# A weight ring of five raw and five rounded buffers in a fused transformer kernel, with the end of its first attention reordered

## The chip, the cores and the metric

The kernel runs on one core of a Trainium2 chip, as one program. The metric is the device time of that program in microseconds (us), median of several executions. The core has TensorE (PE in the profile: matrix products), VectorE (DVE), ScalarE (ACT), GpSimd (POOL) and SyncE (SP), whose queue here issues the weight transfers. The engines run their own instruction streams in order and meet only at semaphores.

## The reference

One call computes two transformer blocks over a sequence of 256 tokens with 1024 channels, batch 1, everything in float32:

```python
cond = silu(c)
for i in range(2):                      # i = 0: NSA, i = 1: MoBA
    shift, scale, gate = split(cond @ ada_w[i] + ada_b[i], 3)
    h = rms_norm(x, norm_g[i]) * (1 + scale) + shift
    x = x + gate * mixer_i(h)           # mixer: (attention(h @ w_in) * silu(z)) @ w_out
x = x + 0.5 * swiglu(rms_norm(x), w_gate, w_up, w_down)        # hidden 2816
x = x + mixed(MLA heads, FoX heads of rms_norm(x) @ w_in) @ w_o
x = x + 0.5 * swiglu(rms_norm(x), ...)
```

NSA is an attention with three branches: one over compressed keys and values (blocks of 32 tokens through a small gelu network whose first matrix is `cmp_w1`), one over selected blocks, one over a window. `ada_w` (twice 1024 x 3072) is the conditioning matrix; it meets a single vector and gives shift, scale and gate. All other weights meet all 256 tokens.

## The kernel before

Weights are the large operand, nearly all of the 161 MB that are read. They are packed in the order of their use into **units** of 128 partitions by at most 1024 float32 (512 KB), some 300 of them, and `unit_list` (L59) fixes that order. SyncE's `fetch(u)` (at L2629) brings unit `u` into `raw[u % NRAW]`, called `w_raw0`, `w_raw1`, ... in the profile. It goes strictly in order, and before each transfer it waits until the unit that held this buffer has been finished with. Who finishes a unit depends on its kind:

- A **split unit** (products with all tokens). ScalarE copies it rounded into `w_hi` (`rounds`, L1105), VectorE subtracts (`rests`, L1673) and writes the rest, rounded, into `w_lo`; TensorE then uses both parts (lines 506, 518, 865), so that float32 accuracy is kept with its faster format. The raw buffer is free when VectorE is done. `w_hi` and `w_lo` have `NSPLIT` buffers each, free when TensorE has streamed them.
- A **conditioning unit** (`ada`). From the NSA gate columns on, ScalarE scales its rows in place by the conditioning vector (L1109, `w_raw<-w_raw,cond`, two instructions a unit, the first unit of a chunk into `ada_acc`) and GpSimd adds them to `ada_acc` (L2548). The raw buffer is free after GpSimd's second sum. The first chunks, at the start, are summed by VectorE or taken by TensorE directly from `w_raw`.
- A **compression unit** (`cmp_w1`), which TensorE reads raw (L613); free after that.

`rounds(u)` and `rests(u)` walk through all units up to `u` plus a look-ahead, 3 units for ScalarE and 2 for VectorE, and skip those that are no split units. In the loops over the NSA gate columns (`nsa_z0`, `nsa_z1`) and the second compression the look-ahead of ScalarE is written out as 4. In the gate columns the units alternate, one gate unit and one conditioning unit, so that unit `u + 4` there is the gate unit after next:

```python
for j, u in enumerate(of["nsa_z0"]):
    rounds(u, 4)
    ...
    scale_chunk(4, j)      # ScalarE scales conditioning unit u + 1
```

The program runs through: conditioning and norm, compressed keys, selection keys, queries with the first compression, queries, second compression, values, NSA gate columns (115 to 146 us), first attention by pairs of heads, NSA's output products (`nsa_out0`, `nsa_out1`), then residual and norm of block two and its first column products (`moba_q0`), MoBA with its own gate columns and conditioning units, the feed-forward network, the mixer, the second feed-forward network. In the gate columns TensorE's stream also holds filling products (L654, L656, L659: maxima of scores), whose results VectorE reduces (L1814), from one set of banks.

At the end of the first attention the output products work on `o`, in float32 parts `o_hi` and `o_lo`. A product by column half, unit and token tile is `tile_products`. The two token tiles `t` of the residual are gated (`half_gated`), added, squared, normed (`tile_mean`), turned by TensorE (`tile_turns`), modulated (`tile_modulate`, four `kp` a tile, scale and shift of the conditioning), rounded (ScalarE) and subtracted (VectorE), and then `moba_q0` can start on that tile.

## Time and profile before

| | us |
|---|---|
| median of 3 executions | 893.62 |
| lowest, highest | 893.41, 893.8 |
| profiled execution, own time | 895.99 |
| profiled execution, span | 894.2 |
| PE busy | 868.4 |
| DVE busy | 612.5 |
| ACT busy | 494.7 |
| POOL busy | 174.6 |

The span is the stretch from the first to the last instruction that the profile shows; own time less span is what lies around it, 1.8 us here, and the profiled execution took 2.4 us more than the median. The profile's page gives busy times, a coarse picture in 40 slices and a list of groups; views of the trace give the waits of an engine, its timeline, or its busy time in a window. An idle time stands in square brackets in a timeline, with the instruction that ended it. ScalarE shows 226.5 us of idle time ahead of the `w_hi` copies, 121.1 us of it ended by TensorE's L518: there it waits for a free `w_hi` buffer.

### The profile page before, as it was taken

What the parts mean: (1) busy time and instruction counts of PE and PEld (TensorE: products, weight loads), DVE (VectorE), ACT (ScalarE), POOL (GpSimd) and SP (SyncE); (2) the same over time, 40 slices, a digit from 0 to 9 for tenths busy, and PEclk for the clock granted to TensorE, in tenths of its full rate; (3) what the DMA queues carried; (4) which work ended last, traced back from release to release, by engine and by line L of the source; (5) the groups of instructions that cost most, each with busy time, mean ns of one, the idle gap of its engine ahead of it and who ended that gap; (6) DMA issues with size and microseconds to landing.
All of it is one profiled execution on the core that took longest, in us unless ns stands there. A gap on an engine that the chain in (4) does not pass through costs nothing.

```text
span 894.2 us, 14775 instructions
## 1 busy us (share of the span) xinstructions
PE 868.4 (97%) x5801; PEld 790.8 (88%) x5801; DVE 612.5 (68%) x976; ACT 494.7 (55%) x780; POOL 174.6 (20%) x189
## 2 busy tenths in 40 slices
PE   3899999999999999999999999999999999999998
PEld 3788899988688889999998888899999899999886
DVE  5875678877877687666665546597668666666552
ACT  3543768555657656544444546677765654444431
POOL 1016345565054520000000004271000000000000
PEclk9999999999999999999999999999999999999999
DMA  9966646456572665666666556553345566666650
GB/s 354 361 203 220 212 147 208 142 162 192 165 240 90 191 198 155 202 200 198 197 192 194 166 155 200 145 162 118 99 139 171 181 195 188 186 188 183 207 176 24
DMA packets 45844, 163.38 MB, mean 183 GB/s; under 512 B 5200, under 2 KB 5584, under 8 KB 45776
## 3 DMA queue, kind: packets, MB, share of 16 engines
q1 hardware_dynamic: 45776, 162.44, 57.4%
q8 instruction: 47, 0.77, 0.3%
q14 instruction: 21, 0.17, 0.1%
HBM read 161.37 MB, written 1.05 MB: 182 GB/s over the span
## 4 chain that ended last, share of the span: by engine, by line
PE 88%; DVE 5%; ACT 3%; DMA 2%; issue 1%; SPq 0%; POOL 0%; DVEq 0%; ACTq 0%
PE bank L518 36%; PE bank L506 34%; PE bank L533 3%; PE bank L703 2%; PE bank L865 2%; PE bank L680 2%; DVE w_lo L1673 1%; DMA x<-in_x 1%; PE bank L705 1%; PE bank L656 1%; DMA w_raw<-in_weights 1%; PE bank L613 1%; PE bank L684 1%; PE bank L759 1%; PE bank L707 1%
## 5 line engine op out<-in xcount | busy, mean ns | idle before, releaser
L1105 ACT ACTIVATE w_hi<-w_raw 128x1024 fp32r<-128x1024 f32 (+2 forms) x249 | 259.5, 1049 | 226.5 <-PE bank L518 121.1
L1673 DVE TENSOR_TENSOR w_lo<-w_raw,w_hi 128x1024 fp32r<-128x1024 f32 (+2 forms) x249 | 301.4, 1221 | 77.5 <-ACT w_hi L1105 76.9
L518 PE MATMUL bank<-h_hi,w_hi 128*128 128x256 f32 x904 | 254.6, 282 | 0.0
L518 PE MATMUL bank<-h_lo,w_hi 128*128 128x256 f32 x904 | 251.8, 279 | 0.0
L518 PE MATMUL bank<-h_hi,w_lo 128*128 128x256 f32 x904 | 251.8, 279 | 0.0
L518 PEld LDWEIGHTS bank<-h_lo,w_hi 128*128 128x128 f32 x904 | 171.4, 190 | 0.5 <-issue 0.2
L518 PEld LDWEIGHTS bank<-h_hi,w_hi 128*128 128x128 f32 x904 | 169.9, 188 | 1.0 <-issue 0.5
L518 PEld LDWEIGHTS bank<-h_hi,w_lo 128*128 128x128 f32 x904 | 169.8, 188 | 0.0
L506 PE MATMUL bank<-w_hi,h_hi 128*128 128x512 f32 (+1 forms) x240 | 96.5, 402 | 2.6 <-DVE w_lo L1673 1.9
L2548 POOL TENSOR_TENSOR ada_acc<-ada_acc,w_raw 128x512 f32<-128x512 f32 x56 | 82.2, 1468 | 68.3 <-ACT w_raw L1109 63.2
L506 PE MATMUL bank<-w_lo,h_hi 128*128 128x512 f32 (+1 forms) x240 | 94.0, 392 | 0.0
L506 PE MATMUL bank<-w_hi,h_lo 128*128 128x512 f32 (+1 forms) x240 | 74.2, 391 | 0.4 <-DVE h_lo L1705 0.4
L506 PE MATMUL bank<-w_hi,a_hi 128*128 128x512 f32 x176 | 68.6, 390 | 0.0
L506 PE MATMUL bank<-w_lo,a_hi 128*128 128x512 f32 x176 | 68.5, 389 | 0.0
L2304 DVE TENSOR_TENSOR act<-bank,rs_row 128x512 f32<-128x512 f32 x22 | 15.2, 692 | 66.9 <-PE bank L518 66.9
L506 PEld LDWEIGHTS bank<-w_hi,h_hi 128*128 128x128 f32 x240 | 45.7, 191 | 12.4 <-issue 3.6
L506 PEld LDWEIGHTS bank<-w_hi,h_lo 128*128 128x128 f32 x240 | 45.5, 191 | 10.4 <-DVE h_lo L1705 0.9
L506 PE MATMUL bank<-w_hi,a_lo 128*128 128x512 f32 x176 | 54.2, 389 | 0.0
L506 PEld LDWEIGHTS bank<-w_lo,h_hi 128*128 128x128 f32 x240 | 45.8, 191 | 8.5
L506 PEld LDWEIGHTS bank<-w_hi,a_lo 128*128 128x128 f32 x176 | 33.0, 188 | 6.9
L506 PEld LDWEIGHTS bank<-w_lo,a_hi 128*128 128x128 f32 x176 | 33.1, 188 | 6.8
L506 PEld LDWEIGHTS bank<-w_hi,a_hi 128*128 128x128 f32 x176 | 33.0, 188 | 6.7
(321 smaller groups left out, 1404.5 us busy)
## 6 DMA issues: line engine op xcount, KB each, us to landing
w_raw<-in_weights SPq DMA_DIRECT2D x298, 512.0 KB, 4.3
w_raw<-in_weights SPq DMA_DIRECT2D x4, 360.0 KB, 3.6
x<-in_x SPq DMA_DIRECT2D x1, 1024.0 KB, 9.7
gate_row<-in_gate_bias SPq DMA_DIRECT2D x2, 512.0 KB, 6.9
out<-x SPq DMA_DIRECT2D x4, 256.0 KB, 3.4
w_raw<-in_weights SPq DMA_DIRECT2D x3, 256.0 KB, 2.6
const<-in_constants SPq DMA_DIRECT2D x1, 285.5 KB, 7.1
cols<-in_columns SPq DMA_DIRECT2D x1, 208.5 KB, 2.6
```

Source lines behind the costliest of these rows:

```text
L506: mm = e.matmul(pb[t][:, 0:n], xs, (wh, wl)[p][:, kk * n:(kk + 1) * n], start=(k + kk == 0 and q == 0 and p == 0), stop=(k + kk == kts - 1 ...
L518: mm = e.matmul(o, ws[p], xs[q], start=(k + kk == 0 and i == 0 and b % 2 == 0), stop=(k + kk == kts - 1 and i == 2 and (b % 2 == 1 or b == ...
L533: mm = e.transpose(bank[0:int(np.prod(src.shape[1:])), o:o + src.shape[0]], src, ident)
L613: mm = e.matmul(bank[:, j * P:j * P + NB], r[:, kk * 256 + j * P:kk * 256 + (j + 1) * P], flat[i][:, k + kk, :], start=(k + kk == 0 and j ...
L656: mm = e.matmul(o, q, k, start=f["t"] == 1 and j == 0, stop=f["t"] == 0 and j == len(f["items"]) - 1, skip_group_check=True)
L680: e.matmul(o, k[:, g, br, j * P:(j + 1) * P], qs[:, ha:hb + 1:2, j * P:S], start=m == 0, stop=False, skip_group_check=True)
L703: mm = e.matmul(o, p[:, a * S + t * P:a * S + (t + 1) * P], v[0], start=True, stop=t == 0)
L865: mm = e.matmul(pairs[pair][t][:, 0:n], xs[q], ws[p], start=(k + kk == 0 and i == 0), stop=(k + kk == kts - 1 and i == 2))
L1105: e.activation(w_hi[i % NSPLIT][:, 0:c], raw[v % NRAW][:, 0:c], ACT.Copy).then_inc(*rounded(v))
L1673: e.tensor_tensor(w_lo[i % NSPLIT][:, 0:c], raw[v % NRAW][:, 0:c], w_hi[i % NSPLIT][:, 0:c].bitcast(F32), ALU.subtract).then_inc(*rested(v))
L2304: e.tensor_tensor(out[:, :, :], bank[:, :].rearrange("p (k t) -> p k t", k=2), row_, ALU.mult).then_inc(*done((f, n)))
L2548: e.tensor_tensor(acc, acc, raw[u % NRAW][:, kk * 512:(kk + 1) * 512], ALU.add).then_inc(*ada_summed((c, k)))
```

## The change

1. **Rings.** `NRAW` goes from 7 to 5 and `NSPLIT` from 4 to 5. Raw buffers and pairs of `w_hi`, `w_lo` of 4 KB a partition each make 7 + 2 x 4 = 15 before and 5 + 2 x 5 = 15 now. The look-ahead, which was derived from `NSPLIT`, is written out as 3 and 2, what it was.
2. **Order of `nsa_out` units.** `out[3]` (last unit of `nsa_out0`) is fetched after `out[6]`, before after `out[5]`.
3. **Order of TensorE at the end of the first attention.** The products of `nsa_out1` are tile products, the first tile's ahead where they can be, one of them behind the first tile's turns; a turned `kp` has a bank of its own.
4. **Modulation.** ScalarE modulates `kp` 1 and 3 of each tile, VectorE 0 and 2; before, VectorE all four. ScalarE's roundings and VectorE's subtractions are put in another order around it.

```diff
-NRAW, NSPLIT = 7, 4
+NRAW, NSPLIT = 5, 5
...
-           + out[2:3] + a[22:] + out[4:6] + out[3:4] + out[6:])
+           + out[2:3] + a[22:] + out[4:7] + out[3:4] + out[7:])
...
-            return banks[((6, 7), (4, 5))[t][kp // 2]], kp % 2 * S
+            return banks[((6, 7, 0, 1), (4, 5, 6, 7))[t][kp]]
...
-                if i in (9, 10):
-                    next(outs[0])
+                for j, t in {9: ((0, 0), (0, 1)), 10: ((1, 0), (2, 0))}.get(i, ()):
+                    out_products(1, j, t)
...
-            for t in range(TT):
-                for half, j in ((0, 3), (1, 2), (1, 3)):
-                    tile_products(f"nsa_out{half}", j, t, 1 + half, (o_hi, o_lo), lambda k, _: o_two("nsa")(k))
+            for half, j, t in ((0, 3, 0), (1, 3, 0), (1, 1, 1), (1, 2, 1), (0, 3, 1)):
+                out_products(half, j, t)
...
-            tile_turns(0, [ada_cols.at(9), o_evicted.at(("nsa", 7))])
+            tile_turns(0, [ada_cols.at(9), o_evicted.at(("nsa", 7)), o_gated.at(("nsa", 3)), o_evicted.at(("nsa", 7))])
+            out_products(1, 3, 1)
...
-            def rounds(u, more=NSPLIT - 1):
+            def rounds(u, more=3):
...
-                if step == 1 and i == 7:
-                    rounds(of["nsa_out0"][3], 0)
+                if step == 1 and i in (7, 8):
+                    rounds(of[f"nsa_out{i - 7}"][3], 0)
...
+            def tile_modulate(t, kp):
...
+                for kk in range(2):
+                    k, o = 2 * kp + kk, kp % 2 * S + kk * P
+                    mod = e.activation(tmp[t][:, o:o + P], bank[:, kk * P:(kk + 1) * P], ACT.Identity,
+                                       bias=ada[:, 1, k:k + 1], scale=ada[:, 1, KT + k:KT + k + 1])
+                mod.then_inc(*act_modulated((1, t, kp)))
...
+            tile_modulate(0, 1)
             tile_round(0, 0)
+            tile_round(0, 1)
...
-            def rests(u, more=NSPLIT - 2):
+            def rests(u, more=2):
```

How the instructions stand. ScalarE at the first compression, where the profile has 71 to 78 us: the rows name buffers, and `w_raw0_in` is the arrival of a transfer into `w_raw0`. Before:

```order
L1105 ACTIVATE w_hi0<-w_raw4 128x1024 [waits w_raw4_in]
L1105 ACTIVATE w_hi1<-w_raw5 128x1024 [waits w_raw5_in]
L1105 ACTIVATE w_hi2<-w_raw6 128x1024 [waits w_raw6_in]
L1352 ACT_TABLE_LOAD [waits zeroed]
L1352 ACTIVATE hid<-bank2,cols 128x4x15 [waits cmp_used]
L1352 ACTIVATE hid<-bank2,cols 128x4x15
L1105 ACTIVATE w_hi3<-w_raw0 128x1024 [waits w_raw0_in]
```

Now:

```order
L1108 ACTIVATE w_hi2<-w_raw2 128x1024 [waits w_raw2_in]
L1108 ACTIVATE w_hi3<-w_raw3 128x1024 [waits w_raw3_in]
L1108 ACTIVATE w_hi4<-w_raw4 128x1024 [waits w_raw4_in]
L1355 ACT_TABLE_LOAD [waits zeroed]
L1355 ACTIVATE hid<-bank2,cols 128x4x15 [waits cmp_used]
L1355 ACTIVATE hid<-bank2,cols 128x4x15
L1108 ACTIVATE w_hi0<-w_raw0 128x1024 [waits w_raw0_in]
```

The instructions and their order are the same. The three copies ahead of the table load read, before, buffers 4 to 6, and the four compression units ahead of them lie in buffers 0 to 3. Now the compression units lie in buffers 3, 4, 0 and 1, so that the second and the third copy (`w_raw3`, `w_raw4`) read buffers that the first and the second compression unit hold until TensorE has used them.

ScalarE in the NSA gate columns, from the first scaled conditioning unit on (117.6 us in the profile). Before:

```order
L1109 ACTIVATE ada_acc0<-w_raw4,cond 128x512 [waits ada_turned,cond_done,w_raw4_in]
L1109 ACTIVATE w_raw4<-w_raw4,cond 128x512
L1105 ACTIVATE w_hi0<-w_raw2 128x1024 [waits w_raw2_in]
L1109 ACTIVATE w_raw6<-w_raw6,cond 128x512 [waits w_raw6_in]
L1109 ACTIVATE w_raw6<-w_raw6,cond 128x512
L1105 ACTIVATE w_hi1<-w_raw4 128x1024 [waits w_streamed,w_raw4_in]
L1109 ACTIVATE w_raw1<-w_raw1,cond 128x512 [waits w_raw1_in]
L1109 ACTIVATE w_raw1<-w_raw1,cond 128x512
L1105 ACTIVATE w_hi2<-w_raw6 128x1024 [waits w_streamed,w_raw6_in]
L1109 ACTIVATE w_raw3<-w_raw3,cond 128x512 [waits w_raw3_in]
L1109 ACTIVATE w_raw3<-w_raw3,cond 128x512
L1105 ACTIVATE w_hi3<-w_raw1 128x1024 [waits w_streamed,w_raw1_in]
```

Now:

```order
L1112 ACTIVATE ada_acc0<-w_raw1,cond 128x512 [waits ada_turned,cond_done,w_raw1_in]
L1112 ACTIVATE w_raw1<-w_raw1,cond 128x512
L1108 ACTIVATE w_hi4<-w_raw1 128x1024 [waits w_raw1_in]
L1112 ACTIVATE w_raw3<-w_raw3,cond 128x512 [waits w_raw3_in]
L1112 ACTIVATE w_raw3<-w_raw3,cond 128x512
L1108 ACTIVATE w_hi0<-w_raw3 128x1024 [waits w_raw3_in]
L1112 ACTIVATE w_raw0<-w_raw0,cond 128x512 [waits w_raw0_in]
L1112 ACTIVATE w_raw0<-w_raw0,cond 128x512
L1108 ACTIVATE w_hi1<-w_raw0 128x1024 [waits w_streamed,w_raw0_in]
L1112 ACTIVATE w_raw2<-w_raw2,cond 128x512 [waits w_raw2_in]
L1112 ACTIVATE w_raw2<-w_raw2,cond 128x512
L1108 ACTIVATE w_hi2<-w_raw2 128x1024 [waits w_streamed,w_raw2_in]
```

The sequence of operations is the same row by row. Before, a `w_hi` copy reads the buffer that was scaled one conditioning unit back (`w_raw4` scaled, then `w_raw6` scaled, then `w_hi1<-w_raw4`); now each reads the buffer that the two rows just above it scale (`w_raw3` scaled, then `w_hi0<-w_raw3`).

VectorE at the end of the first attention, from the last subtraction that stands ahead of the first residual work (about 220 us). Before:

```order
L1673 TENSOR_TENSOR w_lo2<-w_raw5,w_hi2 128x1024 [waits x_in,w_rounded,z_done,gate_row_done]
L1673 TENSOR_TENSOR w_lo3<-w_raw6,w_hi3 128x1024 [waits w_rounded]
L1673 TENSOR_TENSOR w_lo0<-w_raw0,w_hi0 128x1024 [waits w_rounded]
L1673 TENSOR_TENSOR w_lo1<-w_raw1,w_hi1 128x1024 [waits w_rounded]
L2178 TENSOR_TENSOR tmp0<-bank2,gate_row 128x512 [waits w_streamed]
L2184 TENSOR_TENSOR x<-x,tmp0 128x512 [waits y_gated]
L2178 TENSOR_TENSOR tmp0<-bank4,gate_row 128x512 [waits x_added,w_streamed]
L2184 TENSOR_TENSOR x<-x,tmp0 128x512 [waits y_gated]
L2178 TENSOR_TENSOR tmp1<-bank3,gate_row 128x512 [waits w_streamed]
L2189 SCALAR_TENSOR_TENSOR stats<-stats 128x1 [waits squared]
L2184 TENSOR_TENSOR x<-x,tmp1 128x512 [waits y_gated]
L1673 TENSOR_TENSOR w_lo2<-w_raw2,w_hi2 128x1024 [waits w_rounded]
```

Now:

```order
L1690 TENSOR_TENSOR w_lo1<-w_raw4,w_hi1 128x1024 [waits x_in,w_rounded,z_done,gate_row_done]
L2199 TENSOR_TENSOR tmp0<-bank2,gate_row 128x512 [waits w_streamed]
L2205 TENSOR_TENSOR x<-x,tmp0 128x512 [waits y_gated]
L1690 TENSOR_TENSOR w_lo2<-w_raw0,w_hi2 128x1024 [waits w_rounded]
L2199 TENSOR_TENSOR tmp0<-bank4,gate_row 128x512 [waits x_added,w_streamed]
L2205 TENSOR_TENSOR x<-x,tmp0 128x512 [waits y_gated]
L2210 SCALAR_TENSOR_TENSOR stats<-stats 128x1 [waits squared]
L1690 TENSOR_TENSOR w_lo3<-w_raw1,w_hi3 128x1024 [waits w_rounded]
L2221 TENSOR_SCALAR tmp0<-bank6,ada 128x128 [waits x_turned,ada_done]
L2221 TENSOR_SCALAR tmp0<-bank6,ada 128x128
L2199 TENSOR_TENSOR tmp1<-bank3,gate_row 128x512 [waits w_streamed]
L2228 TENSOR_TENSOR h_lo<-tmp0,h_hi 128x2x128 [waits h_rounded] x2
```

Before, four subtractions stand ahead of the first gating (L2178, now L2199); now one does, and the others stand between the pieces of the residual. The first modulation (L2200, now L2221) comes right behind the first norm and one subtraction.

## Rows read from the trace of the kernel before

**Rows 1.** Page, part 1 (busy us, share of the span, instructions of each engine).
```profile
PE 868.4 (97%) x5801; PEld 790.8 (88%) x5801; DVE 612.5 (68%) x976; ACT 494.7 (55%) x780; POOL 174.6 (20%) x189
```

**Rows 2.** Waits of TensorE, whole span: engine, line, releaser: us, times, longest.
```profile
PE bank L506 <- DVE w_lo L1673: 2.7, 2, 1.9
PE bank L865 <- ACT h_hi L1109: 1.6, 3, 0.8
```

**Rows 3.** Windows: length; busy PE, PEld, DVE, ACT, POOL; granted clock; DMA share; GB/s.
```profile
36.00:43.90 7.90, 5.79 (x33) 4.36 (x31) 5.03 (x10) 4.17 (x7) 0.00 (x0) 1.00 0.96 368
43.95:47.35 3.40, 3.05 (x7) 2.16 (x7) 2.09 (x3) 3.40 (x6) 0.00 (x0) 0.50 1.03 419
115.00:150.00 35.00, 34.90 (x278) 33.31 (x277) 29.60 (x43) 24.70 (x42) 21.21 (x14) 1.00 0.65 214
205.00:247.00 42.00, 39.36 (x208) 32.12 (x207) 37.27 (x70) 24.30 (x40) 9.66 (x7) 1.00 0.56 175
```

**Rows 4.** Waits of SyncE's DMA queue, 100 to 150 us.
```profile
SPq L2645 <- POOL ada_acc L2548: 33.7, 8, 11.8
```

**Rows 5.** Timeline of ScalarE, NSA gate columns: start, us, instruction [idle before <-releaser].
```profile
124.04 1.06 ACT L1105 ACTIVATE w_hi<-w_raw 128x1024 fp32r<-128x1024 f32 x1 [2.93 <-DMA w_raw<-in_weights]
125.00 1.32 ACT L1109 ACTIVATE w_raw<-w_raw,cond 128x512 f32<-128x512 f32 x2
127.58 1.06 ACT L1105 ACTIVATE w_hi<-w_raw 128x1024 fp32r<-128x1024 f32 x1 [1.25 <-DMA w_raw<-in_weights]
...
132.52 1.06 ACT L1105 ACTIVATE w_hi<-w_raw 128x1024 fp32r<-128x1024 f32 x1 [2.66 <-DMA w_raw<-in_weights]
...
136.16 1.06 ACT L1105 ACTIVATE w_hi<-w_raw 128x1024 fp32r<-128x1024 f32 x1 [0.25 <-DMA w_raw<-in_weights]
```

**Rows 6.** Timeline of GpSimd, sums of conditioning units in the two stages of gate columns.
```profile
125.79 3.15 POOL L2548 TENSOR_TENSOR ada_acc<-ada_acc,w_raw 128x512 f32<-128x512 f32 x2 [1.71 <-ACT w_raw L1109]
...
289.09 1.29 POOL L2548 TENSOR_TENSOR ada_acc<-ada_acc,w_raw 128x512 f32<-128x512 f32 x1 [9.00 <-ACT w_raw L1109]
```

**Rows 7.** Timeline of SyncE's queue: single weight fetches at four places (the first two at the first compression).
```profile
72.55 0.33 SPq L2645 DMA_DIRECT2D w_raw<-in_weights  x1
...
74.34 0.33 SPq L2645 DMA_DIRECT2D w_raw<-in_weights  x1
...
128.97 0.33 SPq L2645 DMA_DIRECT2D w_raw<-in_weights  x1
...
217.86 0.33 SPq L2645 DMA_DIRECT2D w_raw<-in_weights  x1
...
290.40 0.33 SPq L2645 DMA_DIRECT2D w_raw<-in_weights  x1
```

**Rows 8.** Timeline of TensorE in the NSA gate columns: two fillings, the conditioning row.
```profile
121.05 0.39 PE L654 MATMUL bank<-mask_r,unit_r 128*128 128x512 f32 x1
...
124.95 0.39 PE L654 MATMUL bank<-mask_r,unit_r 128*128 128x512 f32 x1
...
144.29 1.02 PE L547 MATMUL bank<-ada_acc,const 128*128 128x512 f32 x2
```

**Rows 9.** Timeline of VectorE, last subtraction and maxima of the NSA gate columns.
```profile
141.31 1.22 DVE L1673 TENSOR_TENSOR w_lo<-w_raw,w_hi 128x1024 fp32r<-128x1024 f32 x1
142.44 1.28 DVE L1814 TENSOR_REDUCE mx<-bank 128x2 fp32r<-128x512 f32 x2
```

**Rows 10.** Timeline of ScalarE at the two compressions.
```profile
74.28 1.28 ACT L1352 ACT_TABLE_LOAD   x1
...
77.92 0.51 ACT L1352 ACTIVATE hid<-bank,cols 128x60 f32<-128x60 f32 x2 [2.35 <-PE bank L613]
...
100.77 0.51 ACT L1352 ACTIVATE hid<-bank,cols 128x60 f32<-128x60 f32 x2
```

**Rows 11.** Timeline of ScalarE, rounding of attention output near its end.
```profile
219.63 0.63 ACT L1109 ACTIVATE qs<-gated 128x512 fp32r<-128x512 f32 x1 [4.57 <-DVE gated L1882]
```

**Rows 12.** Timeline of TensorE, start of MoBA's last block of gate columns.
```profile
294.57 0.40 PE L506 MATMUL bank<-w_hi,h_hi 128*128 128x512 f32 x1
```

More of the change, by code:

```diff
@@ L867, in tile_products, with out_products @@
                 mm.then_inc(*streamed((u, t)))
+            def out_products(half, j, t):
+                free = [exped.at(("nsa", 7, 1, 1))] if half else [z_done.at(("nsa_z1", 1)), m_reduced.at(("nsa", 23))]
+                tile_products(f"nsa_out{half}", j, t, 1 + half, (o_hi, o_lo), lambda k, _: o_two("nsa")(k), *free)
             def nsa_hook(i):
@@ L878, in nsa_hook @@
                     if i in ((4, 6, 8), (5, 7, 8))[t]:
[L879 to L880 removed]
+                        out_products(0, i // 2 - 2, t)
                 if i in (4, 6):
@@ L895, in tile_turns @@
                     w.wait_ge(*x_scaled.at((1, kp // 2, t)))
[L896 to L904 removed]
+                    w.wait_ge(*free[kp])
+                    turn(turned_tile(t, kp), [(kk * P, scr[:, t, (2 * kp + kk) * P:(2 * kp + kk + 1) * P])
+                                              for kk in range(2)]).then_inc(*x_turned((1, t, kp)))
+            for half, j, t in ((0, 3, 0), (1, 3, 0), (1, 1, 1), (1, 2, 1), (0, 3, 1)):
+                out_products(half, j, t)
             def residual(s, names, first_pair, lhs, ready, free, i=None, turned=()):
@@ L2161, in nsa_hook @@
                     rests(of["nsa_out1"][0], 0)
+                if step_ == 0 and i == 9:
+                    rests(of["nsa_out1"][2], 0)
+                if step_ == 1 and i == 9:
+                    rests(of["nsa_out0"][3], 0)
                 if step_ == 1 and i in (4, 6, 8, 10):
```

86 lines of the change are left out of this document (40 added, 46 removed).

## Prediction

> **What bounds the kernel now.** The page's busy times come first: TensorE is busy 868.4 of 894.2 us [rows 1], so 25.8 us is the most that any change of waits can bring, and the reader should look for what can still be lost rather than won. Next TensorE's waits over the span: only 2.7 us come from `w_lo` and 1.6 us from the rounded `h_hi` at the end of the first attention [rows 2]. Third the windows: from 205 to 247 us, where parts 2 to 4 of the change work, TensorE is idle 42.00 - 39.36 = 2.64 us, and from 115 to 150 us, in the NSA gate columns, 0.10 us [rows 3]. Fourth, behind that full TensorE, what stands late: SyncE's queue waits 33.7 us there for GpSimd's sums [rows 4], and ScalarE's copies wait for the transfers, 2.93, 1.25, 2.66 and 0.25 us [rows 5]. That stage has no idle TensorE, but its weights arrive just in time. Two raw buffers fewer must be judged there.
>
> **The ring in the NSA gate columns (115 to 150 us), the main term.** A raw buffer goes round like this before: copy to `w_hi` at 124.04, the next conditioning unit scaled from 125.00 [rows 5], summed by GpSimd from 125.79 for 3.15 us, thus to 128.94 [rows 6], its buffer's next transfer issued at 128.97 [rows 7], and the copy of what it brings at 132.52 [rows 5]. One turn is 132.52 - 124.04 = 8.48 us, of which 3.55 lie between issue and copy. Between the two copies stands another one, at 127.58, which belongs to a second such turn, shifted by about half; its successor is at 136.16, 8.58 us later [rows 5]. Two turns side by side give a gate block each 4.2 us, and TensorE needs 124.95 - 121.05 = 3.90 us for one [rows 8]. So it is just fed.
>
> With five buffers the order of instructions is the same, but each copy reads the buffer that the two rows above it have scaled. The copy is an in-order instruction: until GpSimd has summed and the transfer has come, ScalarE can't scale the next conditioning unit. The two turns become one, and a gate block comes each 8.5 us. Five copies stand in this chain. The first reads the buffer that the copy at 124.04 reads before; I put it at 124.0. The others follow at 132.5, 141.0, 149.5 and 158.0. (The last turn has one sum fewer, as the first half of a chunk goes to `ada_acc`, and two copies of `tmp` more: about even.) The last of them is at 136.16 before: 21.9 us later.
>
> Not all of this reaches TensorE. Before, the subtraction ends at 142.53, the maxima behind it at 143.72 [rows 9], and the last gate block begins when the conditioning row ends, 144.29 + 1.02 = 145.31 [rows 8]: 1.6 us behind the maxima. After: 158.0 + 1.06 copy + 1.22 subtraction + 1.28 maxima + 1.6 = 163.2. **Term: 163.2 - 145.3 = +17.9 us.** Behind the waiting copy on ScalarE are the remaining scalings; behind VectorE's subtraction the maxima, for which TensorE's fillings wait, so it has nothing to fill the gap with. Lower bound of the term: if the fillings can run ahead, 160.3 - 145.3 = 15.0, and 14 with a first copy 1 us earlier; upper: 20.5, with all five turns at 8.6 and ScalarE's scalings, delayed with the chain, late for the attention's first pairs.
>
> GpSimd may run faster in a quieter stage: a single sum took 1.29 us at 289.09, against 3.15 for two here, 1.58 each [rows 6]. Two sums a turn and four turns make at most 8 x 0.29 = 2.3 us; I take half, **-1.2**. The Trainium skill, "GPSIMD Engine Reference", section "1. Specifications", says that GpSimd shares its SBUF interfaces with VectorE and is disturbed by VectorE instructions with two SBUF inputs. If that rule holds in full, a VectorE that idles more brings the whole 2.3.
>
> **The clock.** From 43.95 to 47.35 us the granted clock is 0.50, 1.2 GHz, behind 7.90 us in which TensorE was busy for 5.79, 73%; at 2.4 GHz it is everywhere else in these windows [rows 3]. In the slowed gate columns TensorE has 3.9 us of work in 8.5, 46%, so I expect the clock to fall there. Inside the chain even doubled work, 7.8 us, is hidden. What stays is the return behind it: 3.40 us at half clock did 3.05 us of busy time worth about half of that, **+1.6** (0 if it never falls).
> The Trainium skill, "TensorE: Matmul & The Clock Gate", section "HAM oscillation — how this bites in real kernels", says that a loop whose wait for data returns each round throttles TensorE anew in every round. By that rule each of the four gaps ends cold; here only what isn't hidden in the chain would count, and that is the third rival.
>
> **The compressions.** The four units that TensorE reads raw hold four of five buffers. The second of the three copies ahead of the table load reads the buffer of the first compression unit, whose transfer is issued at 72.55; the third that of the second, 74.34 [rows 7]. With 3.55 us the third has its data at 77.9, ends at 78.9, the table load (1.28) at 80.2, and the gelu starts there and not at 77.92 [rows 10]: 2.3 us late, of which TensorE can cover a part with the first query unit; I take 1.8. The second compression, with gelu at 100.77 [rows 10], has the same pattern and a written look-ahead of 4: 2.0. **+3.8** for both; 0 if the products behind it hide them, 4.6 if none is hidden.
>
> **The start.** The first 40 us are one stream of transfers, DMA share 0.96 in 36.0 to 43.9 [rows 3]. A shorter ring can only delay requests. A `w_lo` wait of 1.9 us [rows 2] is there already, and each 0.5 us late lengthens it. **+0.5** (0 to 2).
>
> **The end of the first attention.** With five buffers the last `nsa_out1` unit waits for GpSimd's last sum here, the event behind the request at 217.86 before [rows 7]. It has arrived at 221.4 and is copied by 222.4. ScalarE's rounding of the last pair's output stands behind it, at 219.63 before [rows 11]: 2.8 us late. Against it stands what the reordering aims at, the 1.6 us of `h_hi` waits [rows 2]. The moved instructions themselves are the same products; ScalarE takes eight modulations of 128x128, which lie in its idle time. Net **+1.2**. Bounds: -2.6, all idle time of that window gone and no late unit, and +2.8, nothing saved.
>
> **MoBA's gate columns.** The last gate unit there gets its buffer from the sum at 289.09, done at 290.38 [rows 6], request 290.40 [rows 7]. Data at 293.95, copied and subtracted (1.05 + 1.22) at 296.2; the block starts at 294.57 before [rows 12]. **+1.6** (1.0 to 2.0).
>
> From the feed-forward network on each unit is a split unit, free right after its subtraction, and five buffers with a look-ahead of three keep more than one transfer under way; I put it at 0 (to +2). The fifth `w_hi` and `w_lo` pair would let ScalarE run farther ahead, but the look-ahead stays 3, and TensorE waits for `w_lo` just twice: at most -0.5, taken as 0.
>
> **Sum.** 17.9 - 1.2 + 1.6 + 3.8 + 0.5 + 1.2 + 1.6 = +25.4 us. On the profiled execution's own time, 895.99, that is 921.4; it took 2.4 us more than the median of the runs, so the time is 893.62 + 25.4 = 919.0.
>
> **Rivals.**
> 1. *The ring isn't what binds* (faster). The transfers are issued early enough with five buffers, and only the reordered end counts. Place: 205 to 247 us; price: up to -2.6; it decides if no copy waits longer for its transfer than now. For it: TensorE is idle for only 0.10 us in the gate columns. Against: 33.7 us of the queue's waits for GpSimd. It gives 891.0 to 893.6. Chance 0.04, of which 0.03 for faster.
> 2. *Only the small terms*: the gate columns' chain is hidden by work that I don't see, and compressions, start, attention's end and MoBA remain: 3.8 + 0.5 + 1.2 + 1.6 = 7.1, 900.7 (898 to 905). Against it: every filling hangs on the maxima. Chance 0.08.
> 3. *The clock counts in full*: TensorE falls to 1.2 GHz in several gaps, also at the compressions, and the work behind each gap is exposed. Three returns more at 1.6 make +4.8, 923.8, up to 930. Chance 0.18.
> 4. *The fifth pair of rounded buffers does nothing*, since the look-ahead is unchanged. That part of the change then doesn't do what it might seem to; it costs and gives 0 and is in my forecast.
>
> **How the numbers follow.** The forecast with its own range, 911 to 925, has 0.70, and the third rival 0.18 with most of it below 928. Low end: 919.0 less 2.9 (main term at 15.0), less 1.1 (GpSimd's full gain), 1.6 (clock), 3.8 (compressions) would be 909.6 together. High end: 2.6 + 3.8 + some of rival 3, 928. Outside lie rivals 1 and 2 and the far tail of 3, under 0.2. A measurement of this kernel tells about 0.2%, 1.8 us, from no change. Faster 0.03, same 0.02, slower 0.95.
>
> **What would show it.** In the changed kernel's profile: ScalarE's copies in the gate columns some 8.5 us apart, each ended by a transfer; TensorE with a long wait for `w_lo` or the maxima there, four times, busy half of that window, and a granted clock under 1.00; the gelu at the first compression 2 us later; MoBA's last block 1.6 us later relative to its neighbours; the same spans as now from there on. The forecast is wrong if copies in the gate columns stay about 4 us apart, or if TensorE's busy share from 115 to 165 us is above 0.9.

## The result: 38 us slower, and where they went

| | before | after |
|---|---|---|
| median, us | 893.71 (893.41 to 894.33, 4 runs) | 931.62 (929.82 to 937.61, 4 runs) |
| profiled execution, own time | 895.99 | 929.82 |
| profiled execution, span | 894.2 | 928.0 |

The changed kernel takes 1.0435 times as long, 95% interval 1.0413 to 1.0457. The forecast was 919.0 with a range of 909 to 928: the right side, 12.6 us short, and 3.6 us outside the range.

The page of the changed kernel, parts 1 and 2, the slices' rows for TensorE and its granted clock, and two groups of part 5 (busy us, mean ns, idle before them and who ended most of it):

```profile
PE 880.6 (95%) x5801; PEld 799.2 (86%) x5801; DVE 605.0 (65%) x968; ACT 495.2 (53%) x788; POOL 172.7 (19%) x189
...
PE   4899897999989999999999999999999999999998
...
PEclk9999897999999999999999999999999999999999
...
L1108 ACT ACTIVATE w_hi<-w_raw 128x1024 fp32r<-128x1024 f32 (+2 forms) x249 | 256.3, 1046 | 166.6 <-DMA w_raw<-in_weights 59.8
...
L506 PE MATMUL bank<-w_hi,h_hi 128*128 128x512 f32 (+1 forms) x240 | 97.8, 407 | 8.6 <-DVE w_lo L1690 3.8
```

TensorE's busy time against [rows 1] is up by 12.2 us with the same 5801 instructions: that is the lower clock, which part 2 shows in the fifth and the seventh slice. Its idle time went from 25.8 to 47.4 us. Of the idle time ahead of ScalarE's copies 59.8 us now end with a transfer, before 16.8 us; the larger part still ends with TensorE in both. TensorE's waits, whole span:

```profile
PE bank L656 <- DVE mx L1831: 7.2, 3, 5.5
PE bank L506 <- DVE w_lo L1690: 3.8, 3, 2.0
PE bank L506 <- ACT hid L1355: 2.6, 1, 2.6
PE bank L533 <- ACT scr L1112: 2.5, 2, 1.8
...
PE bank L506 <- ACT w_hi L1108: 2.2, 2, 1.7
...
PE bank L864 <- ACT h_hi L1112: 2.1, 1, 2.1
```

Laid beside [rows 2], these are new: the maxima (gate columns), `hid` (second compression), `w_hi` with 1.7 us (first compression), and at the end of the first attention `scr`, 0.2 us before, and a longer `h_hi`.

To place the loss I matched TensorE's instructions of the two traces one to one and took the difference of their start times. It moves only in these stretches (us, profiled executions):

| stretch (time before) | forecast | measured | of it idle time / the rest, lower clock above all |
|---|---|---|---|
| start, to 55 | +0.5 | -0.2 | +0.8 / -1.0 |
| first compression, 70 to 95 | +1.8 | +1.7 | 1.7 / 0 |
| second compression, 95 to 110 | +2.0 | +5.9 | 3.3 / 2.6 |
| NSA gate columns, 115 to 150 | +18.3 | +18.1 | 9.8 / 8.3 |
| end of first attention, 205 to 247 | +1.2 | +4.5 | 4.2 / 0.3 |
| MoBA's gate columns, 283 to 300 | +1.6 | +3.8 | 2.0 / 1.8 |
| the other 600 us | 0 | 0.0 | |
| sum | +25.4 | +33.8 | |

(The expectations below have 4.4 and 3.9 for the last two, and 2.4 for the clock at the second compression.) In the gate columns the two parts hang together: a slow TensorE fills time in which it would have waited.

The median moved by 4.1 us more than the profiled executions. Half of that is the kernel before: its profiled execution is 2.3 us above its median and has a stretch at half clock near 45 us [rows 3]. Three later kernels with the same start (7 raw buffers) have none, and pass that point 2.2 to 2.6 us earlier. Against them the start of the changed kernel costs 2.1 us, and in the traces of other kernels with 5 raw buffers up to 5.6. The other half, 1.8 us, is the changed kernel's profiled execution, the fastest of its four: its granted clock over the span is 0.987, that of the other three 0.983, 0.983 and 0.976. The traces of the kernels below show one place for that. All eight kernels with five raw buffers wait 1.7 to 1.9 us at the first compression; in five of them the granted clock from 70 to 90 us is then 0.91 and the stretch loses 3.2 to 3.4 us, in three, the changed kernel among them, it is 1.00 and the loss is 1.7 to 1.8.

### The profile page after: what moved, and what is told of

Read it like the earlier page. It is cut to its first block, busy times and chain, and to the rows that moved or that the text cites. A ratio compares the mean times of both kernels' runs of the same rounds, so it can differ in the third digit from the quotient of the medians.

```text
span 928.0 us, 14766 instructions
## 1 busy us (share of the span) xinstructions
PE 880.6 (95%) x5801; PEld 799.2 (86%) x5801; DVE 605.0 (65%) x968; ACT 495.2 (53%) x788; POOL 172.7 (19%) x189
## 4 chain that ended last, share of the span: by engine, by line
PE 79%; DMA 6%; ACT 5%; DVE 5%; issue 2%; POOL 2%; SPq 0%; ACTq 0%; POOLq 0%; DVEq 0%
PE bank L518 33%; PE bank L506 31%; DMA w_raw<-in_weights 5%; PE bank L533 3%; POOL ada_acc L2564 2%; PE bank L680 2%; PE bank L703 2%; ACT w_hi L1108 2%; PE bank L864 1%; DMA const<-in_constants 1%; DVE w_lo L1690 1%; PE bank L613 1%; PE bank L705 1%; ACT w_raw L1112 1%; PE bank L684 1%
## 5 line engine op out<-in xcount | busy, mean ns | idle before, releaser
L1690 DVE TENSOR_TENSOR w_lo<-w_raw,w_hi 128x1024 fp32r<-128x1024 f32 (+2 forms) x249 | 297.7, 1215 | 82.1 <-ACT w_hi L1108 81.7
L1108 ACT ACTIVATE w_hi<-w_raw 128x1024 fp32r<-128x1024 f32 (+2 forms) x249 | 256.3, 1046 | 166.6 <-DMA w_raw<-in_weights 59.8
L1546 ACT ACTIVATE act<-act 128x512 f32<-128x512 f32 x22 | 13.9, 633 | 56.1 <-DVE act L2320 56.1
```

What stands on the lines that cost most here:

```text
L1108: e.activation(w_hi[i % NSPLIT][:, 0:c], raw[v % NRAW][:, 0:c], ACT.Copy).then_inc(*rounded(v))
L1546: e.activation(v, v, ACT.Silu).then_inc(*silu_done((f, n)))
L1690: e.tensor_tensor(w_lo[i % NSPLIT][:, 0:c], raw[v % NRAW][:, 0:c], w_hi[i % NSPLIT][:, 0:c].bitcast(F32), ALU.subtract).then_inc(*rested(v))
```

## Experiments

The kernel before ran beside each, at 893.1 to 893.3 us in median.

### Which half of the change costs

The rings of before in the changed kernel:

```diff
-NRAW, NSPLIT = 5, 5
+NRAW, NSPLIT = 7, 4
```

> The changed kernel with the rings of before (7 raw, 4 rounded), so the new order at the end of the first attention and ScalarE's modulations alone. Theory A (the ring makes the whole loss, the rest gives a little): 1 to 2 us faster than before, 892 to 893; TensorE's waits for h_hi at that end go from 1.6 us to under 1. Rival B (the new order itself makes part of the 4.4 us that the end of the first attention lost): 895 to 897, with waits for h_hi of 2 us or more in a stretch where no copy waits for a transfer.

Measured: 900.16 us against 893.11, ratio 1.0087, 1.0069 to 1.0106. The new order is itself a loss, more than rival B had said. In this trace TensorE's matched instructions lose 5.8 us between 216 and 243 us, 4.0 of them idle, and next to nothing anywhere else. ScalarE's and then TensorE's timeline there (start, duration, instruction, [idle before, who ended it]):

```profile
225.96 1.06 ACT L1108 ACTIVATE w_hi<-w_raw 128x1024 fp32r<-128x1024 f32 x1 [6.60 <-PE bank L864]
...
229.64 0.63 ACT L1119 ACTIVATE squares<-x 128x512 f32<-128x512 f32 x1 [2.00 <-DVE x L2205]
...
231.29 1.34 ACT L1112 ACTIVATE scr<-x,stats 128x512 f32<-128x512 f32 x2
```

```profile
232.07 1.33 PE L533 MATMUL bank<-const,scr 128*128 128x128 f32 x8 [3.49 <-ACT scr L1112]
...
242.96 1.27 PE L533 MATMUL bank<-const,scr 128*128 128x128 f32 x8 [1.78 <-ACT scr L1112]
```

With four rounded buffers a copy that the new order has put early on ScalarE waits 6.60 us for TensorE to free one, and a subtraction, the second gating and the squares of the residual stand behind it. This execution is 2.2 us ahead of that of the kernel before at 216 us. With that taken off, the first tile is turned 2.4 us later than before, and TensorE waits 3.49 us for it. The second tile's turns come 10.9 us behind the first's; before it is 239.47 - 231.87 = 7.6. The rest of the 5.8 us is the clock: 0.66 from 232 to 237 us, behind the longer wait.

The rings of the change in the kernel before:

```diff
-NRAW, NSPLIT = 7, 4
+NRAW, NSPLIT = 5, 5
-            def rounds(u, more=NSPLIT - 1):
+            def rounds(u, more=3):
-            def rests(u, more=NSPLIT - 2):
+            def rests(u, more=2):
```

> The kernel before with 5 raw and 5 rounded buffers, nothing else (look-ahead 3 and 2 as before). Theory A: the losses at the two compressions (7.6 us), in the NSA gate columns (18) and in MoBA's gate columns (3.9) are all there, together 29.5; with 1 to 5 us at the end of the first attention: 924 to 930. Copies in the gate columns 8.4 us apart. Rival B (part of it comes from the new order): under 922.

Measured: 927.07, ratio 1.0382, 1.0369 to 1.0395. Most of the loss, in the places named. At the end of the first attention it loses nothing. TensorE's waits in this kernel from 235 to 280 us are those of before, to the tenth:

```profile
PE bank L865 <- ACT h_hi L1109: 1.6, 3, 0.8
PE bank L506 <- DVE w_lo L1673: 0.8, 1, 0.8
PE bank L533 <- ACT scr L1109: 0.2, 1, 0.2
```

So the 4.5 us of that stretch appear only with the new order. The difference of the two ratios, 1.0435 - 1.0382, is 4.7 us, and fits. But the order alone doesn't make all of them. The changed kernel has the forecast's late request there (request, copy, TensorE's product):

```profile
243.39 0.33 SPq L2661 DMA_DIRECT2D w_raw<-in_weights  x1
...
246.93 1.06 ACT L1108 ACTIVATE w_hi<-w_raw 128x1024 fp32r<-128x1024 f32 x1 [2.62 <-DMA w_raw<-in_weights]
...
250.47 0.47 PE L864 MATMUL bank<-w_hi,qs 128*128 128x512 f32 x1 [1.45 <-issue]
```

The request goes out when GpSimd's last sum has ended at 243.37; the subtraction of that unit ends at 250.37, and TensorE's product, which waits 1.45 us, starts right behind it. The view names no releaser for that wait; in the traces of five experiments below with five raw buffers and the new order it is 1.6 to 1.7 us and put down to `w_lo`. With the new order and seven raw buffers it is absent, and so it is with five and the old order: it takes both.

The same with four rounded buffers:

```diff
-NRAW, NSPLIT = 7, 4
+NRAW, NSPLIT = 5, 4
```

> The kernel before with 5 raw and 4 rounded buffers. Theory A: the fifth pair of rounded buffers does nothing where copies wait for transfers, and the look-ahead is 3, so within 1 us of 5 raw with 5 rounded. Rival C (the fifth rounded pair hides a part of the lateness, since a copy needn't wait for TensorE): 2 to 5 us slower than with five rounded.

Measured: 928.39, ratio 1.0401, 1.0385 to 1.0416, 1.3 us above the run before with intervals that overlap. The intervals alone would allow some 3 us. The matched instructions of the two traces don't: at the second compression, in the gate columns and in MoBA they lose the same within 0.2 us, 28.5 and 28.6 in all; at the first compression they differ by the fall of the clock told above. The fifth rounded buffer hides nothing there; rival C falls.

### What makes a short ring expensive

Six raw buffers and four rounded:

```diff
-NRAW, NSPLIT = 7, 4
+NRAW, NSPLIT = 6, 4
```

> The kernel before with 6 raw and 4 rounded buffers. With an even number a gate unit's buffer was held by a gate unit, six earlier, and not by a conditioning unit. Theory A (what costs is that a copy waits for the sum of the unit scaled just ahead of it): the copies in the gate columns no longer stand 8.4 us apart but at the pace of TensorE, about 4 us, so most of the 18 us is gone, and of the compressions' 7.6 us a part: 896 to 902. Rival D (each buffer taken away costs about the same, some 16 us, by transfers asked for later): 908 to 914.

Measured: 903.24, ratio 1.0113, 1.0100 to 1.0126: 10.1 us for the first buffer and 25.2 for the second (928.39 - 903.24, both with four rounded). Rival D is out, theory A was 1 to 7 us too low. Copies are 6.6 us apart once and then 4.2 to 5.7 in the gate columns. Windows of this kernel (length, busy us of PE, PEld, DVE, ACT, POOL, granted clock, DMA share, GB/s):

```profile
137.00:147.00 10.00, 8.59 (x53) 7.83 (x53) 9.39 (x13) 8.04 (x18) 4.13 (x4) 0.81 0.60 201
147.00:155.00 8.00, 8.00 (x52) 7.43 (x52) 6.91 (x13) 4.47 (x8) 5.95 (x4) 0.81 0.87 271
```

TensorE is idle for only 1.4 us of these 18, yet its matched instructions lose 5.3 us there: the low clock, 0.81 on average, takes the larger part.

The five-buffer kernel with the serial chain cut. Only ScalarE's order changes; buffers, transfers and sums don't:

```diff
             for j, u in enumerate(of["nsa_z0"]):
+                if j:
+                    scale_chunk(4, j)
                 rounds(u, 4)
...
-                scale_chunk(4, j)
+                    scale_chunk(4, j)      # j == 0
             for j, u in enumerate(of["nsa_z1"]):
+                scale_chunk(5, j)
                 rounds(u, 4)
...
-                scale_chunk(5, j)
```

> The changed kernel (5 raw, 5 rounded), and in the NSA gate columns ScalarE scales a conditioning unit ahead of the copy that waits for the buffer of the unit before it. Ring, transfers and sums are the same. Theory A (the serial chain of one scaling, sums, transfer and copy costs the 18 us): copies about 4.3 us apart and no longer 8.4, the last of them 14 to 17 us earlier, 914 to 918. Rival E (two raw buffers fewer cost this by themselves, since a transfer can only be asked for when a buffer is free): no change, 928 to 932.

Measured: 918.25, ratio 1.0274, 1.0256 to 1.0291: 13.4 us less than the changed kernel, just above theory A's band. The gate columns lose 3.9 us in this trace in place of 18.1. Rival E falls. ScalarE in the changed kernel:

```profile
131.53 1.06 ACT L1108 ACTIVATE w_hi<-w_raw 128x1024 fp32r<-128x1024 f32 x1 [5.17 <-DMA w_raw<-in_weights]
132.50 1.32 ACT L1112 ACTIVATE w_raw<-w_raw,cond 128x512 f32<-128x512 f32 x2
139.99 1.06 ACT L1108 ACTIVATE w_hi<-w_raw 128x1024 fp32r<-128x1024 f32 x1 [6.17 <-DMA w_raw<-in_weights]
140.95 1.32 ACT L1112 ACTIVATE w_raw<-w_raw,cond 128x512 f32<-128x512 f32 x2
148.38 1.06 ACT L1108 ACTIVATE w_hi<-w_raw 128x1024 fp32r<-128x1024 f32 x1 [6.10 <-DMA w_raw<-in_weights]
```

and in the experiment:

```profile
134.15 1.06 ACT L1108 ACTIVATE w_hi<-w_raw 128x1024 fp32r<-128x1024 f32 x1 [3.93 <-DMA w_raw<-in_weights]
135.12 1.32 ACT L1112 ACTIVATE w_raw<-w_raw,cond 128x512 f32<-128x512 f32 x2
137.01 1.06 ACT L1108 ACTIVATE w_hi<-w_raw 128x1024 fp32r<-128x1024 f32 x1 [0.58 <-DMA w_raw<-in_weights]
137.98 1.32 ACT L1112 ACTIVATE w_raw<-w_raw,cond 128x512 f32<-128x512 f32 x2
142.55 1.06 ACT L1108 ACTIVATE w_hi<-w_raw 128x1024 fp32r<-128x1024 f32 x1 [3.25 <-DMA w_raw<-in_weights]
```

The reader is to see the spacing: 8.46 and 8.39 us, each copy behind a wait of 6 us, against 2.86 and 5.54, two per 8.4 us. The turn of a buffer is as long as it was in [rows 5]; what doubled the time is that only one is under way.

### The clock

TensorE's idle wait at the second compression filled with products that nobody reads:

```diff
             q_turns("nsa_q0", 1, banks[1], hn_scaled.at(("nsa_q1", 1, 0)))
+            w.wait_ge(*heads_placed.at(("nsa_kskw", 1)))
+            for _ in range(11):
+                e.matmul(banks[6][:, :], h_hi[:, 0, 0:P], h_hi[:, 0:2, :], start=True, stop=True)
```

> The changed kernel, with eleven matrix products of 128x512 (about 2.5 us at full clock, their result is overwritten) put into TensorE's wait for the gelu of the second compression, near 104 us. Nothing else changes, no engine waits for them. Theory K (the granted clock of 0.5 from 106 to 112 us follows from TensorE standing still, and it costs 2.4 us there): the clock stays at 1.00 until the gate columns and the values' products end 2 to 2.5 us earlier against ScalarE's gelu. Rival L (the clock falls for another reason, or the products only lengthen the stretch): the values' products start later than the gelu's end or run at the low clock as now, 0 to 2 us slower.

Windows of the changed kernel:

```profile
103.00:112.00 9.00, 5.92 (x17) 4.59 (x18) 6.40 (x9) 6.76 (x11) 3.85 (x8) 0.62 0.80 276
112.00:118.00 6.00, 6.00 (x31) 4.98 (x30) 1.25 (x2) 1.92 (x5) 0.00 (x0) 1.00 0.48 156
```

and of the experiment, then its TensorE's timeline at the filling:

```profile
103.00:112.00 9.00, 7.67 (x52) 6.76 (x52) 5.63 (x8) 5.75 (x11) 3.94 (x8) 1.00 0.90 306
```

```profile
108.30 2.79 PE L821 MATMUL bank<-h_hi 128*128 128x512 f32 x11
110.93 0.40 PE L506 MATMUL bank<-w_hi,h_hi 128*128 128x512 f32 x1
```

This execution runs 4.4 us late, so the values' products lie further on than in the first window; theirs is:

```profile
110.90:113.70 2.80, 2.80 (x14) 2.25 (x13) 2.48 (x3) 2.70 (x5) 0.51 (x2) 1.00 0.87 306
```

The clock stays at 1.00, and the products of the values, which follow, take 0.23 us each and not 0.43. By the matched instructions this kernel was 4.36 us behind the changed one ahead of the filling (its start and first compression were slower) and 1.5 behind after it: 2.9 us won. The twelve products of the values up to 112 us are 2.4 of them; the rest isn't the clock's alone, as ScalarE's gelu also came 0.6 us earlier against the changed kernel. Theory K holds in that stretch. The time, 931.45 us (1.0421, 1.0400 to 1.0442) against 931.62, doesn't show it: the executions of one kernel differ by more, 929.82 to 937.61.

### The end of the first attention

VectorE's last half of the second tile moved ahead:

```diff
-            rests(q0[2], 0)
-            tile_modulate(0, 2)
             half_gated(1, 1)
-            tile_rest(0, 2)
             half_added(1, 1)
+            rests(q0[2], 0)
+            tile_modulate(0, 2)
+            tile_rest(0, 2)
             tile_rest(0, 3)
```

> The changed kernel, and at the end of the first attention VectorE gates and adds the last half of the second tile ahead of the subtraction for the third moba_q0 unit and of its third modulation. Theory F (the 4.4 us lost there come from a chain in which that half waits behind a subtraction, which waits behind a ScalarE copy, which waits for the square of the half before): the second tile is turned 2 to 3 us earlier against the first, and 2 us of the 4.4 come back: 928 to 930. Rival G (the loss is TensorE's order alone, the first tile's turns ahead of the last product): no change beyond 0.5 us in that stretch.

Measured: 934.24, ratio 1.0449, 1.0429 to 1.0468. The second tile's turns came 0.9 us earlier against the changed kernel, the wait of 2.1 us for `h_hi` stayed, and a low clock behind it (0.64 from 272 to 280 us), which the changed kernel's trace doesn't have there, took 2.6. Theory F's 2 us are not there.

Then the whole chain over both queues, ScalarE and VectorE:

```diff
             tile_round(0, 1)
+            rounds(q0[2], 0)
+            tile_modulate(0, 3)
             square_half(1, 1, 0, x_added.at(("nsa", 0, 1)))
-            rounds(q0[2], 0)
-            tile_modulate(0, 3)
             tile_round(0, 2)
             tile_round(0, 3)
+            rounds(q0[3], 0)
             square_half(1, 1, 1, x_added.at(("nsa", 1, 1)))
-            rounds(q0[3], 0)
...
             tile_rest(0, 1)
+            tile_modulate(0, 2)
             half_added(0, 1)
             rests(q0[2], 0)
-            tile_modulate(0, 2)
             half_gated(1, 1)
-            tile_rest(0, 2)
             half_added(1, 1)
+            tile_rest(0, 2)
             tile_rest(0, 3)
```

> The changed kernel (5 raw, 5 rounded) with another order at the end of the first attention: ScalarE's copy of the third moba_q0 unit ahead of the square of the second tile's half, VectorE's third modulation ahead of the subtraction that waits for that copy, and the last half gated right behind. Theory O (the 4.4 us lost there are a chain over ScalarE's and VectorE's queues: add, square, copy, subtraction, modulation, rounding): the wait of 2.1 us for h_hi is gone, the second tile's turns come 2 to 3 us earlier against the first's, 2 to 3 us of the 4.4 come back. Rival G (it is TensorE's order, which turns the first tile ahead of the last product): under 1 us comes back.

Measured: 934.10, ratio 1.0464, 1.0436 to 1.0493. TensorE's timeline, its waits there:

```profile
263.16 1.27 PE L533 MATMUL bank<-const,scr 128*128 128x128 f32 x8 [0.74 <-ACT scr L1112]
269.94 0.50 PE L864 MATMUL bank<-w_hi,h_lo 128*128 128x512 f32 x1 [0.91 <-DVE h_lo L2228]
272.94 1.97 PE L533 MATMUL bank<-const,scr 128*128 128x128 f32 x8 [1.79 <-ACT scr L1112]
```

in place of these in the changed kernel:

```profile
258.48 1.27 PE L533 MATMUL bank<-const,scr 128*128 128x128 f32 x8 [0.73 <-ACT scr L1112]
265.97 0.47 PE L864 MATMUL bank<-w_hi,h_hi 128*128 128x512 f32 x1 [2.09 <-ACT h_hi L1112]
269.37 1.27 PE L533 MATMUL bank<-const,scr 128*128 128x128 f32 x8 [1.76 <-ACT scr L1112]
```

The wait for `h_hi` is gone as theory O said, one of 0.91 for `h_lo` is new, and the second tile's turns come 9.8 us behind the first's and not 10.9: 1.1 us, where 2 to 3 were expected. By the number that is close to rival G. VectorE's gating of the second tile's last half and GpSimd's power for that tile's norm say more, first in the changed kernel, then in this one:

```profile
265.29 0.68 DVE L2199 TENSOR_TENSOR tmp<-bank,gate_row 128x512 f32<-128x512 f32 x1
...
268.00 0.56 POOL L2588 TENSOR_TENSOR stats<-stats 128x1 f32<-128x1 f32 x1 [10.33 <-DVE stats L2210]
```

```profile
268.14 0.69 DVE L2199 TENSOR_TENSOR tmp<-bank,gate_row 128x512 f32<-128x512 f32 x1
...
270.65 1.47 POOL L2588 TENSOR_TENSOR stats<-stats 128x1 f32<-128x1 f32 x1 [8.30 <-DVE stats L2210]
```

The product that TensorE now does behind the first tile's turns has ended 2.7 us after they begin, at 261.1 and 265.8 us. VectorE gates its result 6.8 us after they begin in the changed kernel and 5.0 in this one, with no idle time of its own just ahead. So in both it is VectorE's queue that the last half waits in, longer than for TensorE, and the cut brought the gating forward by 1.8 us. Of these 0.9 went in GpSimd's power, 1.47 us in place of 0.56: a subtraction of VectorE, which no longer waits for its copy, has started 0.16 us ahead of it. The run with all three chains cut has 1.48 there, the changed kernel's own order 0.56. Theory O's chain is thus there, and cutting it didn't pay. TensorE is idle for 3.3 us more than before in this stretch, in the changed kernel 4.2, but the granted clock is 0.58 from 272.9 to 280 us, and with it the stretch loses 6.2 us in this trace, against 4.5. What TensorE's order costs beyond the late unit, neither run tells.

Part 4 of the change alone, ScalarE's modulations in the kernel before (all else of before, a bank for each turned `kp`):

```diff
-            return banks[((6, 7), (4, 5))[t][kp // 2]], kp % 2 * S
+            return banks[((6, 7, 0, 1), (4, 5, 6, 7))[t][kp]]
...
             tile_scales(0)
+            tile_modulate(0, 1)            # ScalarE
             tile_round(0, 0)
             tile_round(0, 1)
             square_half(1, 1, 0, x_added.at(("nsa", 0, 1)))
+            tile_modulate(0, 3)
             tile_round(0, 2)
             tile_round(0, 3)
             rounds(q0[2], 0)
```

> The kernel before with part 4 of the change alone: ScalarE modulates kp 1 and 3 of each turned tile, each turned kp has its own bank, rings of 7 and 4, TensorE's order at the end of the first attention and the order of units as before. Theory A: the waits for h_hi (1.6 us) fall to 0.5 us or less and the time is 0.5 to 1.5 us under the kernel before, 892 to 893. Rival H (ScalarE's modulations delay squares and scales and give back what they save): the same as before within 0.2%, or slower by up to 2 us.

Measured: 895.03 against 893.31, ratio 1.0018, 1.0006 to 1.0030: slower by 1.7 us, rival H. But here TensorE waited 2.1 us for the copy and the subtraction of the third `moba_q0` unit, which I had put behind the roundings. With them ahead:

```diff
             tile_round(0, 1)
+            rounds(q0[2], 0)
             square_half(1, 1, 0, x_added.at(("nsa", 0, 1)))
...
-            rounds(q0[2], 0)
...
             tile_modulate(0, 2)
+            rests(q0[2], 0)
             tile_rest(0, 2)
             tile_rest(0, 3)
-            rests(q0[2], 0)
```

> As the run with part 4 alone (rings of 7 and 4, TensorE's old order, ScalarE modulates two of four), but ScalarE copies and VectorE subtracts the third moba_q0 unit ahead of the last roundings of the first tile. Theory M (part 4 alone lost 1.1 us since that copy stood behind the roundings, and TensorE waited 2.1 us for it): that wait falls to 0.5 us or less, the stretch ends 1.5 us earlier and the time is 0.5 to 1 us under the kernel before, about 892.5. Rival N (splitting the modulation over two engines has no gain, since their steps wait for each other): no better than the kernel before, 893.3 or more.

Measured: 893.51 against 893.18, ratio 1.0009, 0.9994 to 1.0024. No difference. TensorE's waits of this kernel from 205 to 250 us:

```profile
PE bank L864 <- DVE w_lo L1691: 0.9, 1, 0.9
PE bank L533 <- ACT scr L1112: 0.8, 2, 0.6
PE bank L864 <- ACT h_hi L1112: 0.8, 1, 0.8
```

The sum is 2.5 us; before it is 2.6. Of the three `h_hi` waits one of 0.8 is left, and 0.6 of what was saved comes back as a longer wait for the second tile's `scr`. The split modulation is worth nothing measurable: rival N.

### Three chains cut at once

The changed kernel with the scaling first, the attention's end as in the run that cut its chain, and MoBA's gate units ahead of its conditioning units:

```diff
-Z_FIRST = 5
+Z_FIRST = 8
```

> The changed kernel with three serial chains cut: conditioning units scaled ahead of the copies in the NSA gate columns, the order of the run before at the end of the first attention, and in MoBA all eight gate units ahead of the conditioning units, so that none of them takes a buffer that GpSimd's sum has to free. Theory A: against the run with the gate columns alone cut (918.25) MoBA's 3.9 us are gone (the gate block waits for nothing, the clock stays at 1.00) and 2 to 3 us at the attention's end: 911 to 914. Rival E (five raw buffers cost by late requests wherever they are freed late): MoBA's loss stays above 2 us, 915 or more.

Measured: 913.57, ratio 1.0238, 1.0219 to 1.0257. In MoBA the matched instructions lose 0.0 us where the changed kernel loses 3.8 and the run with the scaling first 2.2. TensorE has no wait there at all; its window:

```profile
290.00:310.00 20.00, 20.00 (x106) 16.91 (x105) 16.50 (x22) 14.96 (x25) 9.09 (x18) 1.00 0.47 139
```

The changed kernel at MoBA's last gate block, timelines (request, copy, TensorE's start) and the window behind it:

```profile
320.44 0.33 SPq L2661 DMA_DIRECT2D w_raw<-in_weights  x1
...
324.28 1.06 ACT L1108 ACTIVATE w_hi<-w_raw 128x1024 fp32r<-128x1024 f32 x1 [5.32 <-DMA w_raw<-in_weights]
...
326.74 0.58 PE L506 MATMUL bank<-w_hi,h_hi 128*128 128x512 f32 x1 [1.97 <-DVE w_lo L1690]
```

```profile
326.70:331.00 4.30, 4.26 (x12) 3.41 (x13) 2.29 (x4) 3.43 (x8) 2.50 (x2) 0.60 0.00 0
```

The chain request, copy, subtraction is there as forecast, and behind a wait of 1.97 us the granted clock is 0.60. The attention's end gave nothing back in this kernel: 1.3 us less idle time than in the run with the scaling first, and 1.5 us more by a granted clock of 0.79 from 254 to 262 us. All of the 4.7 us against 918.25 is MoBA and the start's spread, so that the band of theory A was met with one of its two terms missing. What is left, 20 us, is the start, the two compressions (8.1 us here), 3.8 us in the gate columns and 5.1 at the attention's end. No kernel here beats the kernel before.

## Why the prediction was wrong

**The main term was right.** Its mechanism (one turn of scaling, sums, request, transfer, copy where before two lay side by side) stands in the rows, 8.4 to 8.5 us a copy against 8.5 forecast. The cut of the chain alone took 14 us of it away. The chain's 17.9 alone would have been nearly right, 18.1 measured; that 18.3 was as near is luck, since its two corrections were both wrong and nearly cancel. For the clock I added 1.6: the granted clock does fall (0.57 from 142 to 150 us, 0.66 to 159, 0.91 to 163), but while the chain runs a slow TensorE is hidden, as forecast, and from 163 us on the clock is 1.00, so the return cost next to nothing. For GpSimd I took off 1.2: two sums take 3.09 to 3.13 us in the chain and 3.15 in [rows 6], 0.2 us in four turns.

**Where the missing 12.6 us are.** Second compression 3.9, end of the first attention 3.3, MoBA 2.2, less 1.0 for the start and the two terms that were nearly right; 4.1 more lie between the profiled executions and the medians.

**The step that failed first, as its mechanism was wrong: the end of the first attention, "net +1.2".** I let the edit save the 1.6 us of `h_hi` waits in [rows 2] and the ring cost 2.8. Measured is +4.5, 4.2 of it idle time. The late unit did cost, 1.45 us and not 2.8, and only together with the new order. The `h_hi` waits went from 1.6 to 2.1 us in place of to nothing. And `scr`, the scaled rows that are turned, has TensorE wait 2.5 us and not 0.2, which the forecast put at nothing: "The moved instructions themselves are the same products" overlooked that copies, squares, subtractions and gatings of both tiles stand in one line over two in-order queues, in which the second tile's last half is gated 6.8 us behind the first tile's turns. A term of a reordering needs its own chain worked out, with the second tile in it.

**Second: the second compression, "2.0".** I priced three transfers that are requested 1.8 us apart at the 3.55 us of a single one. Transfers that are under way together take longer: the changed kernel's landed 3.4, 5.0 and 4.9 us after their requests at 96.45, 98.24 and 100.09 us, and in the trace of the kernel before the same three took 3.5, 4.7 and 5.0, so that the price stood there to be read. The copies came at 99.84, 103.24 and 105.03, the gelu at 105.99, and TensorE lost 3.3 us in waits.

**Third: the clock, counted once.** Two of the separate waits were followed by a stretch at 1.2 GHz of their own, some 2.5 us at the second compression and 1.8 in MoBA, and neither was in the forecast. With [rows 3] as the only example (a fall behind 73% busy time) I had tied a fall to the long, half-idle stage. The filling products show for the second compression that it follows the idle wait and not the stage. This is the third rival's mechanism; it had named the compressions and not MoBA, and its sum, 923.8 up to 930, comes nearest. Not every wait is followed by a fall: of the three single waits of over 1.9 us outside the start and the gate columns two are (`hid`, MoBA's `w_lo`), the third, for `h_hi`, is not in this trace but in that of the run with the second tile first. The Trainium skill, "TensorE: Matmul & The Clock Gate", section "HAM oscillation — how this bites in real kernels", says that in a loop whose wait for data returns each round every round starts at the low clock. The gate columns are such a loop, and the trace agrees from the second round on: the granted clock is 1.00 from 133 to 142 us, with the first long wait in it, and 0.57 and 0.66 in the two rounds behind.

**Fourth: the start, +0.5, and the base.** The profiled execution of before had a clock fall of its own at 44 us that most executions don't have, so each sum on it lacked 2.3 us. Its own time, 895.99 against a median of 893.62, gave it away; I took the difference for noise of the whole and not for one stall in one place. On that base the start came out at -0.2; against the kernels without the fall it is +2.1, just over the upper bound of 2.

First compression (1.8, measured 1.7, though most of the other traces with five raw buffers lose 3.2 to 3.4 there by the clock), MoBA's wait (1.6, measured 2.0) and the rest of the program (0, measured 0.0) were right in mechanism; MoBA's size was off by the clock. Rival 1 and rival 2 are out. Rival 4 is confirmed for the old order: the fifth rounded pair did nothing without a longer look-ahead. The run with 7 and 4 shows what it may have been for, since the new order with four makes ScalarE wait 6.60 us for one; TensorE's idle time there is about the same, 4.0 us more than before with four and 4.2 with five.

**What stays open.** The new order wasn't run with five rounded buffers and seven raw, as these take 17 buffers of 4 KB where both kernels have 15; its 4.5 us are read as the changed kernel less the ring alone. Within them 1.45 us of idle time are the late unit's, which needs the ring too; how the rest divides between TensorE's order (part 3), the order of the units (part 2, never run alone) and the new places of copies and subtractions is argued from the rows and not shown. The modulation (part 4) alone is shown to cost nothing in the kernel before. How often the clock falls at the start with five raw buffers, the executions here don't tell.

## What to carry to other kernels

When buffers are taken from a ring that units of several kinds share, write down for each in-order instruction whose release frees its buffer. If the releaser stands just ahead of it on the same engine, its whole turn (here 8.4 us) becomes the pace, and moving one instruction ahead of the other wins most of it back (13.4 us here) without a buffer. Price a new wait of TensorE both ways, alone and with the stretch at low clock behind it (here 1.4 to 2.6 us more, but not each time), and price a reordering by its longest chain, not by the waits that it aims at. Take the cost of transfers from those that are in flight together.

## What the hardware showed that I had not expected

- In a stretch of 18 us with 1.4 us of idle TensorE time the granted clock was 0.81, and about 4 us were lost to it (six raw buffers, 137 to 155 us).
- Eleven useless products, 2.79 us together, in a wait of TensorE kept the clock at 1.00, and the twelve products behind them took 2.4 us less.
- The same wait of 1.7 to 1.9 us at the first compression was followed by a low clock, 1.4 to 1.6 us lost, in five of eight traces and in three not.
- GpSimd's small power (128x1) took 0.56 us in the changed kernel and 1.47 where a 128x1024 subtraction of VectorE had started 0.16 us ahead of it.
